# One-column writes by GpSimd behind the gathers of a two-block transformer kernel

### What does this kernel compute?

```python
def _peer(xn, peer_wq, peer_keys, peer_u, peer_v):     # 256 tokens in 2 chunks of 128
    def chunk(xc):
        q = (xc @ peer_wq).reshape(TOKEN_CHUNK, PEER_HEADS, PEER_DQ)      # 8 heads
        ...
        top_s, pos = lax.top_k(cand_s, PEER_TOPK)                         # 16 experts
        e = jnp.take_along_axis(cand_i, pos, axis=-1)
        g = jax.nn.softmax(top_s, axis=-1).astype(xc.dtype)
        u = peer_u[e]
        h = jax.nn.gelu(jnp.einsum('cd,chkd->chk', xc, u))
        return jnp.einsum('chk,chkd->cd', g * h, peer_v[e])
```

### Which lines change?

A helper `paced` writes one column (128 partitions x 1 float) of a scratch tile on GpSimd behind each gather. The second write of a pair signals a semaphore, on which GpSimd waits ahead of the next pair. All pairs but the first four go through it, 504 of 512 gathers. In the cut below, `gather` itself is as it was.

```diff
+            pool.reg_mov(paused_count, 1)
+            nc.gpsimd.memset(pause, 0.0).then_inc(paused, 1)
...
+            def paced(table_in, rows, arrived, b, m, last=None):
+                pool.wait_ge(paused, paused_count)
+                pool.reg_add(paused_count, paused_count, 1)
+                for i in range(2):
+                    gather(table_in, rows, arrived, b, m, last, pair=(i,))
+                    ins = nc.gpsimd.memset(pause[:, i:i + 1], 0.0)
+                ins.then_inc(paused, 1)
...
             def next_u(b, m):
                 pool.wait_ge(u_free, u_count)
                 pool.reg_add(u_count, u_count, 1)
-                gather(peer_u, u_rows, u_in, b, m)
+                paced(peer_u, u_rows, u_in, b, m)
```

More of the change, by code:

```diff
@@ L518, in bass_two_blocks_kernel @@
         rstd = sb("rstd", [P, 2 * NNORM])
-        little = sb("little", [P, 24])
+        little = sb("little", [P, 26])
+        pause = little[:, 24:26]
         flag, spare = little[:, 0:1], little[:, 1:9]
@@ L630, in bass_two_blocks_kernel @@
         v_free = sem("v_batches_free")
+        paused = sem("pairs_of_gathers_paused_after")
         u_in = [sem(f"u_in{m}") for m in range(BATCHES)]
@@ L2722, in _ @@
             v_count = pool.alloc_register("v_count")
+            paused_count = pool.alloc_register("paused_count")
+            pool.reg_mov(paused_count, 1)
+            nc.gpsimd.memset(pause, 0.0).then_inc(paused, 1)
             def gather(table_in, rows, arrived, b, m, last=None, pair=(0, 1)):
@@ L2729, in gather @@
                         bass.IndirectOffsetOnAxis(ap=named[:, b, 2 * m + i:2 * m + i + 1], axis=0)).then_inc(arrived[m] if i == 0 or last is None else last, 16)
+            def paced(table_in, rows, arrived, b, m, last=None):
[5 more added lines that the diff above has]
+                ins.then_inc(paused, 1)
             def fetch_u(b, m, count):
                 pool.wait_ge(u_free, count)
-                gather(peer_u, u_rows, u_in, b, m)
+                paced(peer_u, u_rows, u_in, b, m)
             def fetch_v(b, m, count):
                 pool.wait_ge(v_free, count)
-                gather(peer_v, v_rows, v_in, b, m)
+                paced(peer_v, v_rows, v_in, b, m)
             def next_u(b, m):
@@ L2765, in _ @@
             for m in range(BATCHES // 2, BATCHES):
-                gather(peer_u, u_rows, u_in, 0, m)
+                paced(peer_u, u_rows, u_in, 0, m)
             def first_v(m):
@@ L2772, in first_v @@
                     ps.full(pool, ("query", m, 1) if m < 2 else ("query", m))
-                gather(peer_v, v_rows, v_in, 0, m)
+                paced(peer_v, v_rows, v_in, 0, m)
             pool.wait_ge(v_named, 1)
@@ L2814, in _ @@
                 pool.wait_ge(u_free, (g + 1) * BATCHES + m + 1)
-                gather(peer_v, u_rows, u_in, g % 3, m, {BATCHES - 2: split_in, BATCHES - 1: last_in}.get(m))
+                paced(peer_v, u_rows, u_in, g % 3, m, {BATCHES - 2: split_in, BATCHES - 1: last_in}.get(m))
 def _blocks(w, n):
```

### What did one profiled run look like?

One profiled execution on the slowest core, in us unless ns is written; L12 is line 12 of the kernel. 1 busy time (PEld: TensorE's weight loads), 2 busy tenths in 40 slices (PEclk: granted clock), 3 DMA queues, 4 the chain that ended last, 5 costly groups with the idle time before them and its releaser, 6 DMA issues.

```text
span 1169.3 us, 13029 instructions
## 1 busy us (share of the span) xinstructions
PE 992.7 (85%) x4236; PEld 649.4 (56%) x4236; DVE 764.2 (65%) x1708; ACT 412.4 (35%) x764; POOL 884.3 (76%) x827
## 2 busy tenths in 40 slices
PE   7999989999999999999997777777777777777775
PEld 6889978888888896788532222222222222222222
DVE  3468333566589779589997666666666666654455
ACT  5446564543443746514222111211211121122131
POOL 5976559799999689377777777777777777777771
PEclk9999989999999999999999999999999999999999
DMA  7643425555555442699999999999999999999997
GB/s 272 210 155 125 145 73 198 197 182 180 182 196 206 173 144 109 234 348 408 407 405 410 409 410 409 410 409 409 410 409 410 409 410 409 409 410 409 409 410 283
DMA packets 89729, 356.81 MB, mean 305 GB/s; under 512 B 9681, under 2 KB 9809, under 8 KB 82385
## 3 DMA queue, kind: packets, MB, share of 16 engines
q0 software_dynamic: 73728, 268.47, 57.8%
q1 hardware_dynamic: 15520, 86.15, 21.1%
q10 hardware_dynamic: 432, 1.57, 0.4%
HBM read 355.10 MB, written 1.05 MB: 305 GB/s over the span
## 4 chain that ended last, share of the span: by engine, by line
POOL 35%; PE 28%; issue 15%; DVE 11%; DMA 9%; ACT 1%; POOLq 1%; SPq 0%; DVEq 0%; ACTq 0%
POOL u_row L2727 14%; POOL v_row L2727 13%; POOL w_lo L2678 8%; PE bank L903 7%; DVE u_row L2510 5%; DMA u_row<-peer_u_dram,expert 5%; PE bank L905 4%; PE bank L738 3%; PE bank L740 3%; PE bank L739 3%; DMA v_row<-peer_v_dram,expert_of_v 2%; PE bank L825 2%; PE bank L1233 2%; DMA u_row<-peer_v_dram,expert_of_v 2%; PE bank L1278 1%
## 5 line engine op out<-in xcount | busy, mean ns | idle before, releaser
L1359 PE MATMUL bank<-v_row,diag 128*128 128x512 f32 x928 | 427.6, 606 | 145.8 <-DMA v_row<-peer_v_dram,expert_of_v 144.4
L2678 POOL TENSOR_TENSOR w_lo<-raw,w_hi 128x512 fp32r<-128x512 f32 (+1 forms) x280 | 367.2, 1350 | 81.9 <-ACT w_hi L1498 81.7
L2510 DVE CUSTOM_DVE_ANT_0 u_row<-u_row,bank 128x1024 f32<-128x1024 f32 x256 | 301.5, 1218 | 188.9 <-DMA u_row<-peer_u_dram,expert 188.8
L1359 PEld LDWEIGHTS bank<-v_row,diag 128*128 128x128 f32 x928 | 168.2, 190 | 404.9 <-issue 234.6
L2727 POOL DMA_INDIRECT u_row<-peer_u_dram,expert x256 | 246.5, 963 | 97.9 <-issue 70.3
L2727 POOL DMA_INDIRECT v_row<-peer_v_dram,expert_of_v x240 | 228.2, 951 | 73.1 <-issue 70.7
L1793 ACT ACTIVATE diag<-consts,mixw 128x128 f32<-128x128 f32 x256 | 79.5, 389 | 440.7 <-DVE mixw L2525 287.3
L1498 ACT ACTIVATE w_hi<-raw 128x2048 fp32r<-128x2048 f32 x71 | 135.7, 1912 | 74.5 <-PE bank L740 29.0
L903 PE MATMUL bank<-hT_high_and_low,w_hi 128*128 128x512 f32 x352 | 124.8, 399 | 0.0
L905 PE MATMUL bank<-hT_high_and_low,w_lo 128*128 128x256 f32 x352 | 98.8, 281 | 0.0
L903 PEld LDWEIGHTS bank<-hT_high_and_low,w_hi 128*128 128x128 f32 x352 | 66.1, 188 | 16.7 <-POOL w_lo L2678 0.5
(11 more groups left out here) (300 smaller groups left out, 1453.9 us busy)
## 6 DMA issues: line engine op xcount, KB each, us to landing
raw<-stream_dram SPq DMA_DIRECT2D x74, 1024.0 KB, 4.9
u_row<-peer_u_dram,expert POOLq DMA_INDIRECT x256, 10.7
v_row<-peer_v_dram,expert_of_v POOLq DMA_INDIRECT x240, 11.8
raw_late<-stream_dram SPq DMA_DIRECT2D x3, 1024.0 KB, 4.9
raw_late<-stream_dram SPq DMA_DIRECT2D x4, 512.0 KB, 6.1
residual<-x_in_dram SPq DMA_DIRECT2D x2, 512.0 KB, 4.5
out_dram<-residual SPq DMA_DIRECT2D x4, 256.0 KB, 2.4
consts<-consts_in_dram SPq DMA_DIRECT2D x1, 840.0 KB, 11.8
```

The source lines that it names most:

```text
L1359: ins = mm(accs[half][:, :], diag[:, 2 * m + i, :], row[:, half * 512:(half + 1) * 512], start=False, stop=True, skip_group_check=True)
L2510: ins = v.tensor_tensor_reduce(out=row_of_u, in0=row_of_u, in1=hn_tile[:, :], scale=1.0, scalar=0.0, op0=ALU.mult, op1=ALU.add, accum_out= ...
L2678: ins = nc.gpsimd.tensor_tensor(w_lo[r][:, cols], source[:, cols], w_hi[r][:, cols].bitcast(F32), ALU.subtract)
```

### What were the times without the change?

| what | value |
|---|---|
| median of 3 runs | 1170.08 us (1170.04 to 1171.11) |
| the profiled execution: own time / span | 1171.11 / 1169.3 us |
| busy: TensorE / VectorE / ScalarE / GpSimd | 85% / 65% / 35% / 76% |
| from 750 to 1143 us: DMA share, rate, gathers issued | 1.03, 410 GB/s, 312 |
| granted TensorE clock, mean | 0.991 |

### What did the forecast say?

Transfers bind before (1.28 us a gather); with 0.10 us for the write and 0.05 us for gaps the interval becomes 1.40 us and GpSimd's issuing binds. 504 x 0.15 = 76 us more issuing, 55 us net: 1225 us, range 1182 to 1285 us.

### Faster or slower?

Slower: a run takes 13.5% more time than it did.

The changed kernel takes 1327.78 us (median of 8 runs, 1324.03 to 1331.12) where the kernel before took 1170.06 us beside it (median of 8, 1169.1 to 1171.28): slower by a ratio of 1.1347, 95% interval 1.133 to 1.1363, or 158 us. The profiled execution took 1326.05 us, its span 1324.2 us; the spans lie 154.9 us apart.

The account below looks back on a forecast made before the run.

Parts of the forecast that it names:

- the sum: End of the gathers: eighth gather at 505.6 us, last issue at 1135 us, 76 us more to 1211 us, landing at 1216 us.
- the break-even: GpSimd's issuing against the transfers: the added time per gather above which the change loses, put at 0.04 us.
- The 0.30 us ahead of a gather should stay, and may hide the wait between pairs.: GpSimd between gathers: the existing 0.30 us stays and may cover the pair's wait; 0.05 us a gather estimated for gaps.
- the strongest way to the other side: Write runs inside the 0.30 us, interval at or below 1.28 us: 1170 or 1168 us; chance faster 0.09, within 0.2% 0.08.
- The bad case: GpSimd around each write: a gap of 0.2 us on both sides would make it 1300 us; no chance of its own given.

### Why was the prediction wrong?

**The main cause.** GpSimd, ahead of each pair of gathers, waits for the write that it has just issued, and the next gather then starts 0.79 us behind the write in place of 0.19 us. That is 0.60 us in each of 252 pairs, 151 us where the whole loss is 158 us. With all writes and waits kept and only the wait put one pair later, so that it was always met, the kernel took 1178.6 us in place of 1327.8 us.

**Right: what bounds, and the direction.** The prediction said that the transfers bind before, at 1.28 us a gather against 1.25 us of issuing, and that beyond 0.04 us added per gather GpSimd's issuing binds. Which engine binds came out so. The queue did empty: the median landing fell from 11.5 to 5.5 us, the rate from 410 to about 330 GB/s, and the end moved with the last issue. The last gather issued starts at 1311.4 us in place of 1144.2 us, 167 us later; 12 us come back because it lands in some 4 to 5 us and not in 16 to 18 us; the tail of 9 us is unchanged. 167 - 12 = 155 us, the difference of the spans.

**A slip in the sum.** It put the last issue of the kernel before at 1135 us, by 504 intervals of 1.25 us, although its own rows had it at 1144.2 us; the mean interval is 638.6 / 504 = 1.27 us. So it started 9 us low, and took the queue at the end to be worth 20 us where it was worth 11 to 12 us; the break-even would have been 0.02 us a gather, not 0.04 us. Without the slip the forecast would have been 1234 us, still far off.

**The step that failed: "The 0.30 us ahead of a gather should stay, and may hide the wait between pairs."** It was estimated at 0.05 us of gaps a gather. Measured is 0.60 us a pair, 0.30 us a gather: six times as much. The 0.10 us gap of dependent GpSimd arithmetic was taken as the price of a wait. Such an instruction is ready at once: an extra write put behind the same wait started 0.07 us behind the register addition, while the gather took 0.72 us from there. And the idle 0.30 us in the rows before were seen where no wait held GpSimd; they say nothing of the gather's delay behind an unmet wait. With the writes kept and every wait met, the gap with its write stayed at 0.30 us. Why the unmet wait costs the gather so much is open: that the gather is made ready only behind it fits all runs, and no record shows it.

**The write was mis-sized too, the other way.** It was priced at 0.10 us a gather and costs nothing that can be seen between two gathers: within a pair the interval stays 1.25 us, with 0.11 us of write and 0.19 us of idle time in place of 0.30 us. What was told as the strongest way to the other side, the write inside the 0.30 us, did happen, but it was the smaller half of the change. Together the two terms were put at 0.15 us a gather, 76 us; measured are 0.30 us, 151 us.

**Left out: interruptions.** From the eighth gather to the last, issuing took 804.9 us after and 638.6 us before. The difference of 166 us is 15 us more than the waits. Some 16 us are what long idle times in the record after exceed the usual ones by: three of 2.4 to 2.7 us, five of 1.5 us and fourteen of 1.1 to 1.2 us, where the kernel before has one above 1 us in all. With other waits outside the loop and the same instructions in it, the loop's idle time was 9 us shorter.

**The bad case.** The prediction gave 1300 us for "a gap of 0.2 us on both sides of the write". That is the sum for 0.2 us of gaps a gather in all (504 x 0.30 = 151 us); twice 0.2 us would make it about 1400 us. That the waits also cost 151 us is chance: they cost it as 0.60 us once a pair, not around each write; the 9 us of the slip and the 15 us of interruptions lie between 1300 us and what was measured.

**The change's own purpose.** A longer interval brings nothing here: an emptier queue didn't raise the rate in any run. With each wait put one pair later, so that it was met, the median landing was 7.9 us in place of 11.5 us, and the rate stayed at 409 to 410 GB/s. With a wait for every fourth pair, a mean interval of 679.6 / 504 = 1.35 us, the median landing was 5.9 us, the rate about 392 GB/s, and the kernel took 1199.2 us. The most that an emptied queue could give back is its length, 12 us at the end, and that was paid for by later issues.

### What carries over to other kernels?

Price a wait by what stands behind it, not by the gap seen between cheap instructions: the same met signal let a small write go in 0.07 us and a gather in 0.72 us. If GpSimd has to wait ahead of an indirect DMA, let the wait be one that has been met (a pair later: all but 9 of 158 us back), or let the gather carry it, which the order in which two waits are stated can decide (0.27 in place of 0.77 us). Where issuing at 1.25 us and transfers at 1.28 us are this close, anything that lengthens the interval is paid per gather, 512 times. What doesn't lengthen it, as the write in the idle time between two gathers, is free.

### What did the runs show of the hardware?

- A write of one column between two gathers of GpSimd is free: 1.25 us from gather to gather with and without it (0.94 + 0.11 + 0.19 and 0.94 + 0.30 us). A further write between an unmet wait and the gather costs about 0.03 us a pair (1.88 in place of 1.85 us).
- With unmet waits the gather starts 0.76 to 0.88 us behind the end of the signalling write if another instruction carries the wait, 0.27 us if the gather does. A met wait costs nothing in the interval (1.25 us).
- The loop has stalls that depend on more than its instructions. The page's row of the instruction queue (packets, MB, share) shows 21 packets before and 38 in the changed kernel:

```profile
q14 instruction: 38, 0.31, 0.1%
```

It shows 38 also in the run with the wait one pair later, and 21 to 24 in all others; those two are the runs with idle times of 2.4 us and more in the loop. The same row for 710 to 1060 us alone, when GpSimd is in its loop in every kernel, reads in the changed kernel:

```profile
q14 instruction: 13, 0.11, 0.1%
```

In the run with the wait one pair later it reads 12 packets, and all others have none there. In the changed kernel the three longest stalls stand at the three returns to the head of the loop (751, 904 and 1057 us), and of the idle times of 1.1 us three stand in each turn, at the same gathers. The Trainium skill, Runtime: NRT & Kernel Launch, section "Instruction fetch mechanics", says that a taken branch whose target isn't in the two pages at hand stalls until the page is fetched. The packets and the stall of 2.4 to 2.7 us at each return agree with it; which page each stall waited for, no run here shows, nor why the two kernels fetch in the loop and the others don't.

- The five idle times of 1.5 us are something else: they stand ahead of every 84th gather (the 114th, 198th, 282nd, 366th and 450th), not once in a turn, and the four other kernels in which each pair waits for the write just issued have theirs (1.3 to 1.6 us) at the same five gathers, without instruction packets in the loop. With a wait for every fourth pair three of the five are there; the kernel before and the one with the wait one pair later have none. What they are stays open.
